# Early weight casts, two accumulator banks, a separate copy of the signed scores, ScalarE normalisations and transposes across head groups in an eight-core two-layer kernel

## The chip, the cores and the metric

The kernel runs as one program on 8 cores of one Trainium2 chip (four cores to a die: 0 to 3 and 4 to 7). The metric is the device time of the slowest core in microseconds (us), the median of several runs. Five engines of a core work side by side, each on its own list of instructions: TensorE (PE: matrix products and transposes), VectorE (DVE), ScalarE (ACT), GpSimd (POOL) and SyncE (SP, which issues most of the DMAs). They are held in step by semaphores alone.

## The reference, cut to what matters

Two layers over 1024 tokens of width 1024, all in float32. The first normalises its input, projects it to many parts, and mixes three branches: a pooling mixer, a sparse attention and a short convolution, each weighted with a gate; an MLP follows. The second layer has a spatial gating, a sliding-window attention and an attention over a memory. The change lies in the sparse attention and in the gates beside it.

```python
def dsa_attention(q, qi, wi, c, ki):          # 8 heads, latent width 128, k_top = 256
    def block(args):                          # 128 queries at a time
        s = einsum('bqhd,bkd->bqhk', qib, ki)
        score = einsum('bqhk,bqh->bqk', relu(s), wb)
        score = where(causal, score, -inf)
        _, sel = lax.top_k(score, k_top)      # the 256 best keys of each query
        c_sel = c[sel]
        logits = einsum('bqhd,bqkd->bqhk', qb, c_sel) * ATTN_SCALE
        p = softmax(where(valid, logits, -inf))
        return einsum('bqhk,bqkd->bqhd', p, c_sel)

# in hybrid_layer
y_b = attn @ w_b
y_c = short_conv_mixer(cb, cc, cu, conv_w) @ w_c
g = sigmoid(g_raw + b_gate).reshape(B, L, 3, D_MODEL)
m = g[:, :, 0] * y_a + g[:, :, 1] * y_b + g[:, :, 2] * y_c
```

## The kernel before

**Tiling.** Each core computes its own tokens, in two query blocks: block 0 with 912 keys and block 1 with 1040 (`KEYS`). A float32 product is made of three TensorE products over a high and a low half of each operand (`three`: high by high, high by low, low by high). The weights come from memory as panels of 512 KB. SP loads a panel (`raw`), ScalarE casts it to its high half (`ring_hi`, line 1018), GpSimd subtracts for the low half (`ring_lo`, line 2051), and TensorE multiplies with both (`columns`, line 595). A panel's place in the ring is loaded and cast again only when the one before in it is used up, and each engine takes its panels in one fixed order, so a late panel holds up those behind it.

**An order written out by hand.** There is no planner: every engine's order around the attention is spelled out in loops of its own. What the engines share is the list `FILLERS`, 16 weight products that fill TensorE's time beside the attention: four gate tiles (g2 4 to 7), four tiles of the convolution branch (wc 0 to 3) and eight gate tiles (g1 0 to 7). `FILL_FIRST` says how many go ahead of the logits of heads 2 and 3, `FILL_NEXT` how many in all ahead of the first transposes, and `FILL_AT` at which blocks of the attention the others go; the last goes behind it. All accumulate in one bank of the accumulator memory (bank 7), so each waits until ScalarE (`gate_of`, line 1188) or VectorE has read the one before (`open_tile`).

**The search** (lines 1205 to 1213 on ScalarE, 1653 to 1675 on VectorE) finds each query's 256th best score bit by bit in 31 rounds. In a round VectorE counts block 0 and ScalarE counts block 1 with a Sign; VectorE picks the next candidate `cand` from both counts. Other tiles lie beside it. Ahead of it the scores are multiplied in place by a sign per query (`turn_by`), and behind it `choose(b, step)`, eight steps on VectorE, multiplies them back (line 1699) and makes them into a mask that is 0 for a chosen key and very negative for another. Block 0's eight steps run before the attention, block 1's in its first group, one beside each block of keys. The last step needs `unseen`, a 1 MB table that SP loads ahead of panel g2 6.

**The attention** runs in four groups g of four heads each: query block b = g // 2, half of the heads g % 2. A head n = 4g + h is worked as follows. TensorE: `logits(n)` (line 757). VectorE: `mask(n)` adds the mask and finds the maximum (lines 1743 to 1752). ScalarE: `exp(n)` in place, with the row's sum (line 1225). VectorE: `probabilities(n)`, a reciprocal of the sum and a multiplication of the whole row (line 1760). Then for each block r of 128 keys and four heads at once: TensorE `turn(g, r)`, four transposes of the probabilities (line 786); ScalarE `prob_high` (line 1233) and VectorE `prob_low` (line 1765), the halves; TensorE `weigh(g, r)`, three products with the keys. Groups 0 and 1 have 8 blocks, groups 2 and 3 have 9 (`NCH`). At the end of a group ScalarE and VectorE write the halves of its output (`o_hi`, line 1256, `o_lo`, line 1792), which the next group's `weigh(g, 0)` waits for.

The order around one block r of group g is, on TensorE: a filler if `FILL_AT` has one, `turn(g, r + 2)`, `logits` of one head of the next group (r < 4), `weigh(g, r)`. `turn(g, 0)` and `turn(g, 1)` stand ahead of the group's blocks and wait for all four heads' multiplications:

```python
for g in range(4):
    turn(g, 0)                       # waits: prob_done >= 4 * g + 4
    turn(g, 1)
    for r in range(NCH[g]):
        if (g, r) in FILL_AT: filler(FILL_AT[g, r])
        if r + 2 < NCH[g]:    turn(g, r + 2)
        if g < 3 and r < 4:   logits(4 * (g + 1) + r)
        weigh(g, r)
```

On ScalarE a block is fill, `prob_high(g, r + 2)`, `exp` (r of 1 to 4); on VectorE fill, `prob_low(g, r + 2)`, `mask` (r < 4), `probabilities` (r of 2 to 5), and in group 0 one step of `choose(1, r)`. Key 1024 and up of block 1 (the 16 columns called the tail) come from 24 thin products, made in one piece behind `logits(1)` in bank 0 (`TAIL_BANK`) and copied to `tail_s` by ScalarE.

## Time and profile before

| what | value |
|---|---|
| runs shown | 664.51, 670.82, 672.82 us; median 670.82 us |
| the profiled execution | 672.23 us |
| its longest span, from the first to the last instruction | core 1, 670.0 us |
| spans of the other cores | 655.7 (core 3) to 667.0 us (core 0) |
| mean granted clock of TensorE | 0.94 on cores 0 and 1, 0.98 to 0.985 on the others |
| busy share of core 1's span | TensorE 94%, its weight loads 88%, VectorE 68%, GpSimd 62%, ScalarE 58% |
| read from memory | 102.4 MB, 154 GB/s over the span |

All rows are of core 1, the slowest of the profiled execution. Times on the rows are microseconds from the span's start; the span and the time of the execution differ by 2.2 us that lie ahead of the first instruction or behind the last. The clock is the one granted to TensorE, 1.0 being 2.4 GHz and 0.50 being 1.2 GHz. On core 1 the attention lies between 207 and 331 us.

### The profile page before, as it was taken

The numbers are of one execution on the slowest core, as the hardware profiler recorded it, in microseconds if no ns is written. First come the engines' busy times: TensorE is split into PE (matmuls) and PEld (weight loads), VectorE is DVE, ScalarE is ACT, GpSimd is POOL, SyncE is SP. The second block draws the span as 40 slices with busy tenths as digits, with TensorE's granted clock in tenths as the row PEclk, the third lists the DMA queues.
The fourth block names the chain that finished last, engine by engine and source line by source line (L and its number), as shares of the span: only waits on it lengthen the run. The fifth ranks groups of instructions, "written<-read, shape, count | busy, mean of one in ns | idle before, by whom it ended". The sixth has DMA issues, their size and how long they took to land.

```text
span 670.0 us, 12156 instructions; the slowest of 8 cores (655.7 to 670.0 us)
## 1 busy us (share of the span) xinstructions
PE 626.8 (94%) x4632; PEld 591.4 (88%) x4632; DVE 453.1 (68%) x830; ACT 387.3 (58%) x644; POOL 417.5 (62%) x521
## 2 busy tenths in 40 slices
PE   2989999999999899998999999999999999988895
PEld 1889999999999899876899999999999999976683
DVE  3862898889878789877368765765766344436874
ACT  4763776577885546555466563543543654466762
POOL 1345899879994796510494664754655555755684
PEclk9989888888887899998999999999999999999979
DMA  8633344535555353204154458757955566646630
GB/s 262 228 95 95 95 120 133 157 111 177 161 153 170 112 156 96 65 0 126 52 170 161 156 189 261 218 173 167 340 180 142 154 206 189 198 151 222 210 108 32
DMA packets 29009, 103.69 MB, mean 155 GB/s; under 512 B 3332, under 2 KB 3976, under 8 KB 28824
## 3 DMA queue, kind: packets, MB, share of 16 engines
q1 hardware_dynamic: 28056, 99.72, 48.4%
q10 hardware_dynamic: 896, 3.21, 1.5%
q8 instruction: 37, 0.61, 0.4%
q14 instruction: 20, 0.16, 0.1%
HBM read 102.38 MB, written 0.53 MB: 154 GB/s over the span
## 4 chain that ended last, share of the span: by engine, by line
PE 71%; DVE 9%; POOL 6%; DMA 5%; ACT 5%; issue 2%; SPq 1%; POOLq 0%; DVEq 0%; ACTq 0%
PE ps L595 65%; POOL ring_lo L2051 4%; DMA raw<-in_panels 3%; PE ps L657 2%; PE ps L786 2%; ACT ring_hi L1018 2%; DMA raw_more<-in_panels 1%; POOL more_lo L2051 1%; PE ps L715 1%; DVE pt_lo L1765 1%; DMA x_rows<-in_x_rot 1%; DVE logit L1760 1%; DVE logit L1743 1%; DVE x_rows L1459 1%; DVE relu_s L1440 1%
## 5 line engine op out<-in xcount | busy, mean ns | idle before, releaser
L2051 POOL TENSOR_TENSOR ring_lo<-raw,ring_hi 128x256 fp32r<-128x256 f32 (+1 forms) x376 | 310.8, 860 | 166.8 <-ACT ring_hi L1018 166.6
L1018 ACT CAST ring_hi<-raw 128x1024 fp32r<-128x1024 f32 (+1 forms) x127 | 131.0, 1039 | 38.9 <-PE ps L595 30.8
L595 PE MATMUL ps<-xo_hi,ring_hi 128*128 128x256 f32 (+1 forms) x344 | 105.5, 307 | 1.3 <-ACT gate L1188 1.3
L595 PE MATMUL ps<-xo_lo,ring_hi 128*128 128x256 f32 (+1 forms) x344 | 103.9, 302 | 0.0
L595 PE MATMUL ps<-xo_hi,ring_lo 128*128 128x256 f32 (+1 forms) x344 | 103.7, 301 | 0.0
L595 PE MATMUL ps<-hn_hi,ring_hi 128*128 128x256 f32 x352 | 100.4, 285 | 1.2 <-POOL ring_lo L2051 0.9
L595 PE MATMUL ps<-hn_lo,ring_hi 128*128 128x256 f32 x352 | 99.6, 283 | 0.0
L595 PE MATMUL ps<-hn_hi,ring_lo 128*128 128x256 f32 x352 | 99.6, 283 | 0.0
L2051 POOL TENSOR_TENSOR ring_lo<-raw_more,ring_hi 128x256 fp32r<-128x256 f32 (+1 forms) x72 | 57.4, 828 | 43.4 <-ACT ring_hi L1018 43.4
L595 PEld LDWEIGHTS ps<-xo_hi,ring_hi 128*128 128x128 f32 x344 | 73.5, 214 | 4.7 <-issue 4.1
L595 PEld LDWEIGHTS ps<-xo_lo,ring_hi 128*128 128x128 f32 x344 | 73.6, 214 | 0.2
L595 PEld LDWEIGHTS ps<-xo_hi,ring_lo 128*128 128x128 f32 x344 | 73.7, 214 | 0.0
L595 PEld LDWEIGHTS ps<-hn_hi,ring_hi 128*128 128x128 f32 x352 | 67.5, 192 | 2.6 <-POOL ring_lo L2051 1.3
L595 PEld LDWEIGHTS ps<-hn_lo,ring_hi 128*128 128x128 f32 x352 | 67.5, 192 | 0.2 <-issue 0.2
L595 PEld LDWEIGHTS ps<-hn_hi,ring_lo 128*128 128x128 f32 x352 | 67.5, 192 | 0.0
L1408 DVE TENSOR_TENSOR ring_lo<-raw,ring_hi 128x1024 fp32r<-128x1024 f32 (+1 forms) x33 | 43.1, 1307 | 10.0 <-ACT ring_hi L1018 9.8
L595 PE MATMUL ps<-a_hi,ring_hi 128*128 128x256 f32 x176 | 49.8, 283 | 0.0
L595 PE MATMUL ps<-a_lo,ring_hi 128*128 128x256 f32 x176 | 49.8, 283 | 0.0
L595 PE MATMUL ps<-a_hi,ring_lo 128*128 128x256 f32 x176 | 49.8, 283 | 0.0
L1018 ACT CAST ring_hi<-raw_more 128x1024 fp32r<-128x1024 f32 (+1 forms) x33 | 33.3, 1021 | 20.3 <-PE ps L595 14.4
L1210 ACT ACTIVATE tested<-score,cand 128x1040 f32<-128x1040 f32 x31 | 36.1, 1164 | 11.2 <-DVE cand L1670 11.0
L1534 DVE SCALAR_TENSOR_TENSOR score<-relu_s,w_tok,score 128x456 f32<-128x456 f32 (+2 forms) x40 | 35.4, 884 | 6.6 <-ACT relu_s L1139 3.3
(431 smaller groups left out, 1708.1 us busy)
## 6 DMA issues: line engine op xcount, KB each, us to landing
raw<-in_panels SPq DMA_DIRECT2D x137, 512.0 KB, 3.7
raw_more<-in_panels SPq DMA_DIRECT2D x33, 512.0 KB, 4.7
x_rows<-in_x_rot ACTq DMA_DIRECT2D x4, 512.0 KB, 13.8
x_rows<-in_x_rot SPq DMA_DIRECT2D x4, 512.0 KB, 14.1
rows<-in_rows SPq DMA_DIRECT2D x1, 1538.0 KB, 10.0
raw_more<-in_panels SPq DMA_DIRECT2D x4, 384.0 KB, 4.1
raw<-in_panels SPq DMA_DIRECT2D x4, 384.0 KB, 3.7
mem_rows<-in_mem SPq DMA_DIRECT2D x2, 512.0 KB, 4.2
```

What stands on the lines that cost most here:

```text
L595: mm = pe.matmul(out_, a[x], b[y], start=first and i == 0, stop=last and i == 2)
L657: mm = pe.transpose(ps[:, 4 + c % 4, o:o + k], row[:, P * c:P * c + P], ident[0:k, 0:k])
L715: mm = pe.matmul(ps[:, 4 + r, 0:w], a[32 * r:32 * r + 32, hg, P * blk:P * blk + P], kk[32 * r:32 * r + 32, k0:k0 + w], start=i == 0, stop= ...
L786: mm = pe.transpose(ps[0:k, n % 2, P * h:P * h + P], logit[:, g % 2, h, P * r:P * r + k], ident[:, :])
L1018: act.copy(w_parts(p)[0], raw_of(p)).then_inc(whi_done, 1)
L1210: act.activation(part(tested, 1), part(score, 1), ACT.Sign, bias=of(cand, 1), accum_out=of(count, 1)).then_inc(lead_done, 1)
L1408: dve.tensor_tensor(lo, raw_of(p), hi, ALU.subtract).then_inc(wlo_dve, 1)
L1440: dve.tensor_tensor_reduce(squares_junk, x_rows[:, r, :], x_rows[:, r, :], 1.0, 0.0, ALU.mult, ALU.add, ss[:, r:r + 1]).then_inc(row_sq_dv ...
L1459: dve.tensor_scalar(own_rows[:, r - 7, :] if r >= 7 else x_rows[0:n, r, :], x_rows[0:n, r, :], rstd[0:n, r:r + 1], None, ALU.mult).then_in ...
L1534: dve.scalar_tensor_tensor(out=score[:, a:a + w], in0=relu_s[:, r, 0:w], scalar=w_tok[:, blk, h:h + 1], in1=score[:, a:a + w], op0=ALU.mul ...
L1743: o = dve.tensor_tensor_reduce(logit[:, g % 2, h, 0:main], flat(logits_bank(n), main), score[:, SC_AT[b]:SC_AT[b] + main], 1.0, SENT, ALU. ...
L2051: o = pool.tensor_tensor(lo[:, wide * j:wide * j + wide], src[:, wide * j:wide * j + wide], hi[:, wide * j:wide * j + wide], ALU.subtract)
```

## The change

- `FILL_FIRST` goes from 3 to 5 and `FILL_NEXT` from 5 to 6: five fillers ahead of logits(2) and logits(3), one behind them, and none at block 6 of group 0.
- Fillers 1 and 3 accumulate in bank 0 (`OTHER_BANK`), so each of the first five waits for the filler before the last; from filler 5 on there is one bank again. The tail's products move to bank 1 and come in four pieces, two heads behind each of fillers 1 to 4, and ScalarE copies them between exp(1) and exp(2).
- The casts of panels g2 6 and g2 7 are issued in two of the last three search rounds; SP loads `unseen` ahead of wc 0, two panels later.
- The signed scores have a buffer of their own (`signed_s`), which the search reads; `score` stays as it was, and line 1699 goes.
- ScalarE multiplies a row by the reciprocal (`normalised`, counted by `prob_act`) for head 2 and for heads 4 to 15; VectorE multiplies heads 0, 1 and 3 and still makes all reciprocals.
- VectorE does `probabilities` ahead of `mask` in a block, not behind it; its part of the first five fillers goes between `probabilities(0)` and `mask(2)`.
- A block turns the one two further on also across the end of a group (`two_on`): turn(g + 1, 0) and turn(g + 1, 1) stand ahead of weigh of group g's last two blocks, and ScalarE's and VectorE's halves likewise. turn(g, 0) waits for `prob_done` 3 and `prob_act` 4g + 1.

The diff, without the semaphore's declaration, the place of the new buffer and the changed counts in `choose`:

```diff
-FILL_BANK = 7
-FILL_FIRST, FILL_NEXT = 3, 5
-FILL_AT = [(0, r) for r in range(7)] + [(1, 0), (2, 0), (3, 3)]
+FILL_BANK, OTHER_BANK, IN_OTHER = 7, 0, (1, 3)
+FILL_FIRST, FILL_NEXT = 5, 6
+FILL_AT = [(0, r) for r in range(6)] + [(1, 0), (2, 0), (3, 3)]
...
-STEP_BANK, TAIL_BANK = 2, 0
+STEP_BANK, TAIL_BANK = 2, 1
...
+        signed_s = place("signed_s", [P, sum(KEYS)], F32, XROWS + 24 * D)
...
-            return FILL_BANK if key in FILLERS else BANK_OF[key]
+            if key in FILLERS:
+                return OTHER_BANK if FILLERS.index(key) in IN_OTHER else FILL_BANK
+            return BANK_OF[key]
...
+        def by_act(n):
+            return n == 2 or n >= 4
...
+        def two_on(g, r):
+            return (g, r + 2) if r + 2 < NCH[g] else (g + 1, r + 2 - NCH[g])
...
-                    if PANELS[p] == ("g2", 6):
+                    if PANELS[p] == ("wc", 0):
...
-                        if n == 0:
-                            has_left(LAST_IN[FILL_BANK])
-                        before = FILLERS[n - 1] if n else None
+                        if n < 2:
+                            before = LAST_IN[bank_of(key)]
+                        else:
+                            before = FILLERS[n - 2 if n <= IN_OTHER[-1] + 1 else n - 1]
...
-                        pe.wait_ge(prob_done, 4 * g + 4)
+                        pe.wait_ge(prob_done, 3)
+                        pe.wait_ge(prob_act, 4 * g + 1)
                     if n == 0:
+                        has_left(FILLERS[IN_OTHER[-1]])
+                    if n == 1:
                         pe.wait_ge(tail_read, 1)
-                        has_left(LAST_IN[1])
...
-                has_left(LAST_IN[TAIL_BANK])
-                for h in range(HEADS):
+                def tail(h):
                     mm = three(ps[:, TAIL_BANK, META * h:META * h + META], [a[:, h, P:OWN] for a in (q_hi, q_lo)], [a[:, T - META:T] for a in (c_hi, c_lo)], True, True)
-                mm.then_inc(tail_full, 1)
...
-                for key in FILLERS[:FILL_FIRST]:
+                for n, key in enumerate(FILLERS[:FILL_FIRST]):
                     filler(key)
+                    if n == 1:
+                        has_left(LAST_IN[TAIL_BANK])
+                    if n:
+                        tail(2 * n - 2)
+                        tail(2 * n - 1)
                 logits(2)
                 logits(3)
                 for key in FILLERS[FILL_FIRST:FILL_NEXT]:
                     filler(key)
+                turn(0, 0)
+                turn(0, 1)
                 for g in range(4):
-                    turn(g, 0)
-                    turn(g, 1)
                     for r in range(NCH[g]):
                         if (g, r) in FILL_AT:
                             filler(FILL_AT[g, r])
-                        if r + 2 < NCH[g]:
-                            turn(g, r + 2)
+                        if CH0[g] + r + 2 < CH0[4]:
+                            turn(*two_on(g, r))
...
-                    act.activation(part(tested, 1), part(score, 1), ACT.Sign, bias=of(cand, 1), accum_out=of(count, 1)).then_inc(lead_done, 1)
-                    prepare(min(PANEL_AT["cb", 0] + 1 + PACE * i // 10, PANEL_AT["wa", 3] + 2))
+                    act.activation(part(tested, 1), part(signed_s, 1), ACT.Sign, bias=of(cand, 1), accum_out=of(count, 1)).then_inc(lead_done, 1)
+                    prepare(min(PANEL_AT["cb", 0] + 1 + PACE * i // 10, PANEL_AT["wa", 3] + 2 + min(2, max(0, i + 3 - TOP_BIT))))
...
-                act.wait_ge(tail_full, 1)
-                act.copy(tail_s[:, :, :], ps[:, TAIL_BANK, 0:HEADS * META].rearrange("p (h k) -> p h k", h=HEADS)).then_inc(tail_read, 1)
-
                 for key in FILLERS[:FILL_FIRST]:
-                    fill(key, HOME - 2)
+                    fill(key)
...
+                def normalised(n):
+                    g, h = divmod(n, 4)
+                    nk = KEYS[g // 2]
+                    act.wait_ge(inv_done, n + 1)
+                    act.activation(logit[:, g % 2, h, 0:nk], logit[:, g % 2, h, 0:nk], ACT.Copy, scale=inv_sum[:, g % 2, h:h + 1]).then_inc(prob_act, 1)
...
+                    if h == 1:
+                        act.wait_ge(tail_full, 1)
+                        act.copy(tail_s[:, :, :], ps[:, TAIL_BANK, 0:HEADS * META].rearrange("p (h k) -> p h k", h=HEADS)).then_inc(tail_read, 1)
                     if h == 2:
-                        fill(FILLERS[FILL_FIRST], HOME - 2)
-                for key in FILLERS[FILL_FIRST + 1:FILL_NEXT]:
-                    fill(key)
+                        fill(FILLERS[FILL_FIRST])
+                normalised(2)
+                prob_high(0, 0)
+                prob_high(0, 1)
                 for g in range(4):
-                    prob_high(g, 0)
-                    prob_high(g, 1)
                     for r in range(NCH[g]):
                         if (g, r) in FILL_AT:
                             fill(FILL_AT[g, r])
-                        if r + 2 < NCH[g]:
-                            prob_high(g, r + 2)
+                        if CH0[g] + r + 2 < CH0[4]:
+                            prob_high(*two_on(g, r))
                         if g < 3 and 1 <= r < 5:
                             exp(4 * (g + 1) + r - 1)
+                        if g < 3 and 2 <= r < 6:
+                            normalised(4 * (g + 1) + r - 2)
...
-                    dve.tensor_scalar(part(score, b), part(score, b), of(turn_by, b), None, ALU.mult).then_inc(signed, 1)
+                    dve.tensor_scalar(part(signed_s, b), part(score, b), of(turn_by, b), None, ALU.mult).then_inc(signed, 1)
...
-                        dve.tensor_scalar(x, x, of(turn_by, b), None, ALU.mult).then_inc(done, 1)
...
+                    if by_act(n):
+                        return
...
-                for h in range(4):
+                mask(0)
+                mask(1)
+                probabilities(0)
+                for key in FILLERS[:FILL_FIRST]:
+                    fill(key)
+                for h in (2, 3):
                     mask(h)
-                    if h:
-                        probabilities(h - 1)
+                    probabilities(h - 1)
                 probabilities(3)
-                for key in FILLERS[:FILL_NEXT]:
+                for key in FILLERS[FILL_FIRST:FILL_NEXT]:
                     fill(key)
+                prob_low(0, 0)
+                prob_low(0, 1)
                 for g in range(4):
-                    prob_low(g, 0)
-                    prob_low(g, 1)
                     for r in range(NCH[g]):
                         if (g, r) in FILL_AT:
                             fill(FILL_AT[g, r])
-                        if r + 2 < NCH[g]:
-                            prob_low(g, r + 2)
+                        if CH0[g] + r + 2 < CH0[4]:
+                            prob_low(*two_on(g, r))
+                        if g < 3 and 2 <= r < 6:
+                            probabilities(4 * (g + 1) + r - 2)
                         if g < 3 and r < 4:
                             mask(4 * (g + 1) + r)
```

## Rows read from the trace of the kernel before

**Rows 1.** Spans and mean granted clocks of two cores.

```profile
core 1: 670.0 us, clock 0.940
core 2: 663.1 us, clock 0.982
```

**Rows 2.** The page: the chain that ended last, shares by engine.

```profile
PE 71%; DVE 9%; POOL 6%; DMA 5%; ACT 5%; issue 2%; SPq 1%; POOLq 0%; DVEq 0%; ACTq 0%
```

**Rows 3.** TensorE's waits, 210 to 330 us: total us, times, longest us.

```profile
PE ps L786 <- DVE pt_lo L1765: 2.2, 3, 1.0
PE ps L595 <- DVE pt_lo L1765: 2.1, 4, 1.0
PE ps L595 <- ACT gate L1188: 2.0, 3, 0.7
```

**Rows 4.** Windows: us, busy PE, PEld, DVE, ACT, POOL; PEclk, DMA share, GB/s.

```profile
215.00:216.00 1.00, 1.00 (x7) 1.00 (x7) 1.00 (x3) 0.08 (x1) 0.84 (x1) 0.50 1.21 270
...
233.00:234.00 1.00, 0.66 (x5) 0.69 (x6) 0.17 (x1) 1.00 (x2) 1.00 (x2) 0.81 0.00 0
...
288.00:289.00 1.00, 0.30 (x1) 0.30 (x2) 0.96 (x4) 0.93 (x3) 0.00 (x0) 1.00 0.00 0
...
314.00:315.00 1.00, 0.80 (x5) 0.80 (x5) 0.75 (x2) 0.00 (x0) 0.00 (x0) 0.50 0.84 193
```

**Rows 5.** The chain of waits, 205 to 330 us: start us, us, what.

```profile
236.60 0.87 PE ps L786 x8
...
265.43 0.45 PE ps L786 x4
...
266.51 0.68 DVE pt_lo L1765
...
267.30 0.71 DVE logit L1760
...
271.43 1.66 DVE score L1724
...
318.50 3.53 PE ps L595 x27
```

**Rows 6.** Timeline of ScalarE: start us, us, instruction, [idle before, releaser].

```profile
234.14 1.98 ACT L1018 CAST ring_hi<-raw 128x1024 fp32r<-128x1024 f32 x2
...
306.85 1.16 ACT L1225 ACTIVATE logit<-logit,neg_max 128x1040 f32<-128x1040 f32 x1 [0.69 <-DVE neg_max L1752]
307.92 0.19 ACT L1225 ACTIVATION_READ_ACCUMULATOR logit<-logit,neg_max 128x1 f32 x1
308.01 0.57 ACT L1233 CAST pt_hi<-ps 128x512 fp32r<-128x512 f32 x1
...
312.83 1.07 ACT L1233 CAST pt_hi<-ps 128x512 fp32r<-128x512 f32 x2
```

**Rows 7.** Timeline of VectorE.

```profile
212.95 0.69 DVE L1699 TENSOR_SCALAR score<-score,turn_by 128x912 f32<-128x912 f32 x1
...
290.21 0.76 DVE L1760 TENSOR_SCALAR logit<-logit,inv_sum 128x1040 f32<-128x1040 f32 x1
...
304.52 0.68 DVE L1765 TENSOR_TENSOR pt_lo<-ps,pt_hi 128x512 fp32r<-128x512 f32 x1
305.12 1.21 DVE L1743 CUSTOM_DVE_ANT_0 logit<-ps,score 128x1024 f32<-128x1024 f32 x1
```

**Rows 8.** Timeline of TensorE, the first block of group 2.

```profile
291.89 0.36 PE L595 MATMUL ps<-xo_hi,ring_hi 128*128 128x256 f32 x1
...
294.82 0.60 PE L786 MATMUL ps<-ident,logit 128*128 128x128 f32 x4
295.17 0.48 PE L595 MATMUL ps<-c_hi,q_hi 128*128 128x512 f32 x1
...
296.65 0.39 PE L595 MATMUL ps<-pt_hi,ck_hi 128*128 128x512 f32 x1
...
297.35 0.60 PE L786 MATMUL ps<-ident,logit 128*128 128x128 f32 x4
```

## What the change was predicted to do

> **What bounds the kernel now.** Read first the spans of the cores: the last one decides, and it is core 1, 7 us behind core 2, with a mean granted clock of 0.94 against 0.98 [rows 1]. Then the chain of waits over the whole span: 71% of it is TensorE, so a microsecond in which TensorE idles or runs slowly is a microsecond of the result, unless a later stage makes it up [rows 2]. After the attention (from 331 us) the chain is TensorE again, so I pass every change through to the end, one to one.
>
> Inside the attention, 210 to 330 us on core 1, TensorE's named waits are 6.3 us: 2.0 for gates that free the one filler bank (three times), 4.3 for the low halves of the probabilities, at the ends of the head groups [rows 3]. The windows of one microsecond show a second loss: clock 0.50, that is the 1.2 GHz level, at 215 and again at 314 us, and 0.81, between the two levels, until 234 us [rows 4]. The 0.50 at 215 comes right behind the 24 thin tail products (16 columns each); it lasts for about four such windows, 3.6 us, and costs 3.6 x (1 - 0.50 / 0.81) = 1.4 us. The 0.50 at 314 comes behind a stretch in which TensorE waited for VectorE.
>
> The chain in the attention then tells three stages apart. In group 0 it is TensorE alone. At the end of group 0 it passes through VectorE: the last head's multiplication at 267.30 and the choice of block 1's keys, which ends at 271.43 + 1.65 = 273.1. At the end of groups 1 and 2 it alternates between TensorE and VectorE's multiplications (the one that ends group 1 is at 290.21) [rows 5, 7].
>
> **What the change costs, part by part.** All on core 1, against its profiled execution of 672.2 us (span 670.0 and 2.2 around it); the median shown is 670.8, 1.4 below. Times inside a stage count from its first filler.
>
> *Casts in the search.* Two casts, 1.98 together [rows 6], enter the last search rounds. ScalarE's Sign is half of each round and waits for them; part of them fits into its gaps, so I take half, 1.0. The signing pass over block 0 that goes is 0.69 long [rows 7]. So the first mask is 0.3 us later: hidden, since on this core TensorE still has fillers then. Bounds 0 and +1. The loads of the two panels leave from behind the 1 MB mask, and the casts leave the gates' path: that is what lets the second bank work. Signing block 1 back (the same line over 1040 columns) goes too; it lies in group 0 beside TensorE.
>
> *Two banks, spread tails.* The three gate waits go: -2.0 [rows 3]. The thin products come in sixes between fillers, so the 0.50 at 215 us should not come: -1.4.
>
> *One filler fewer behind the products.* Before, two fillers stand between logits(3) and the first turn; now one, as five go ahead. The chain from the end of logits(2): mask, head 1's multiplication, mask(3), exp(3), reciprocal, multiplication: 0.3 to start + 1.2 + 0.8 + 1.6 (1.73 in the rows, from the mask at 305.12 to the exp at 306.85) + 1.2 + 0.2 + 0.7 to 1.2, about 6.3 us [rows 6, 7]. TensorE has logits(3), 1.4, and a filler, 3.2, between its 2.93 at full clock and 2.93 / 0.81 = 3.6: 4.6 [rows 8]. New stall 1.7. Stage sum -2.0 - 1.4 + 1.7 = **-1.7** (bounds -0.5 and -3.4). The turn then comes about a microsecond later than at 236.6 [rows 5], with a filler more done.
>
> *Group 0.* That filler is missing at r = 6, where it covered the last normalisation. Turn(0,7) runs at 265.43, prob_low at 266.51, head 7's reciprocal 0.2 before 267.30 [rows 5]. ScalarE now multiplies. An exp of 1040 columns takes 1.16, and the next instruction starts 1.16 behind it, of which 0.09 is the accumulator read [rows 6]; so I price the new normalisation at 1.07 from start to start, 1.16 to the result, and 0.1 less for 912 columns. It ends near 268.4; TensorE was free at 266.5. Turn(1,0), which now stands ahead of weigh(0,6), waits 2.0 us and both products behind it. Then two turns and two products, 2.1, give 270.5. Before, filler(1,0) began at 271.8 with 2.9 of filler in it, that is 268.9 without. **+1.7** (0 if all heads were ready; 2.2).
>
> *Group 1.* Choose steps 6 and 7 now queue behind prob_low of turn(1,0) and turn(1,1), so the choice ends near 274.3 instead of 273.1; o_hi, a cast, a gate, prob_high and prob_low stand ahead of mask(8), and exp(8) starts near 279.1. From there ScalarE sets the pace: prob_high 0.48 (two take 1.07), exp 1.16, normalisation 1.07 make 2.71 for each block, where TensorE needs 0.35 (turn) + 1.48 (logits) + 0.70 (product) = 2.53 [rows 6, 8]. Behind exp(8) the normalisations start at 3.4, 6.1 and 8.8; the last has to wait for prob_high, prob_low (0.60) and a reciprocal (0.2) and starts at 11.3, done at 12.5, so at 291.6. VectorE's last multiplication ended at 290.21 + 0.76 = 290.97 [rows 7]. But then the two products of the old order were done; in the new one turn(2,0) holds weigh(1,6) and weigh(1,7) back: 2.1 of work instead of 0.8. Filler(2,0) starts at 293.8 in place of 291.89 [rows 8], while the filler less of group 0 is worth 2.9: 4.8 lost over both groups, **+3.1** here. TensorE stands idle 5.7 us ahead of turn(2,0).
>
> *Groups 2 and 3.* By the same walk the last normalisation ends 19.6 behind filler(2,0); two turns and two products make 22.0; turn(3,2) goes at once, weigh(3,0) waits for o_hi and o_lo (1.7), weigh(3,2) comes at 25.8. Before it was 318.50 - 291.89 = 26.6 [rows 5, 8]. **-0.8**: here the early turns pay, as group 3 begins without a filler.
>
> *Clock.* The 5.7 us pause is longer and emptier than the one ahead of 314 us, behind which the rows show 0.50 for 3.5 us. Half of the clock lost while the filler runs: **+1.5** (0 to 1.7).
>
> Sum: -1.7 + 1.7 + 3.1 - 0.8 + 1.5 = +3.8. That is 676.0 for an execution like the profiled one, and 670.8 + 3.8 = **674.6** for the median. A change of 2% (13.4 us), about what a measurement of this kernel can tell from no change, is far outside.
>
> The row that speaks for the sign is the price of one multiplication: 0.76 on VectorE, some 1.16 on ScalarE [rows 6, 7]. The Trainium skill, ScalarE: Activation LUTs, section Rules for kernel authors, says that multiplications belong on VectorE. By it thirteen moved multiplications cost 13 x 0.4 = 5 us of engine time, by the walk 3.8 of the end, since part of it is hidden.
>
> **Rivals.**
>
> A, the other side: the last normalisation of a group comes before TensorE reaches the next group's turn, and the early turns hide all. Group 1 would then be TensorE's work, about 17.3 instead of 20.1 (-2.8), group 0 loses only its present gaps (-0.4), group 2 saves some 4.5, the stage ahead 1.7: -9.4, 661.4. It decides at the block's pace on ScalarE: 2.71 against 2.53. For it: VectorE is relieved of 13 multiplications and both signing passes, and was at 3.1 a block (prob_low 0.60, mask 1.6, multiplication 0.86), more than ScalarE will be. Against: the serial hand-over, prob_high, prob_low, reciprocal, normalisation, which ends 5 us after TensorE arrives. Half of that is thinkable: 669.
>
> B: the clock. If TensorE falls to 0.50 at each pause (ahead of turn(0,0) and at the ends of groups 0 and 2 too), two more times 1.5: 677.6, to 681 if 0.81 also lasts through group 0. Against: in 288 to 291 us it idled about 1.5 us and stayed at 1.0. The Trainium skill, TensorE: Matmul & The Clock Gate, section Part 1, says that the throttled clock is the default and activity releases it; it would let every longer pause be paid twice, which rows at 314 us bear out and those at 288 do not.
>
> C: no core is held at 0.81 in an execution. Then cores like core 2 are last, at 663.1 [rows 1]; there the stage ahead is bound by the search and the masks, and gains more (some 3.6 instead of 1.7): 664.5, the lowest run shown, + 1.9 = 666.4. That is a matter of the execution, not of the change.
>
> D: the banks bring nothing, because the fillers wait for weights instead: 674.6 + 2.0 = 676.6; inside the forecast's range.
>
> **How the numbers follow.** Forecast (with D) 0.45, its own range 671 to 679. A 0.2, B 0.2, C 0.15. The range 661 to 681 takes in A and leaves out A together with C, and the worse end of B. Over 2% faster (below 657.4) needs A and C at once: 0.03. Over 2% slower (above 684.2) needs B with the low clock through the whole attention: 0.04. Within 2%: 0.93.
>
> **What would show it.** Right: no gate wait between fillers and no 0.50 behind the search; an idle TensorE of 1 to 2.5 us ahead of the first turn and of turn(1,0), 4 us or more ahead of turn(2,0), each released by ScalarE's normalisation; the chain through ScalarE where it went through VectorE's multiplications; weigh(3,0) closer behind group 2. Wrong: normalisations far from 1.1 us, a group 1 shorter than 20.1, or a first turn at 236 with six fillers done.

## The result and the profile after

| | median, us | runs |
|---|---|---|
| before | 669.5 | 664.5 to 672.8, 4 runs |
| changed | 678.1 | 673.8 to 681.9, 4 runs |

The ratio is 1.0151, 95% interval 1.0111 to 1.0192: the changed kernel is 1.1 to 1.9% slower, about 10 us, where 674.6 and +3.8 us were forecast. The ratio is taken over fast runs alone, so it lies above the quotient of the two medians, which differ by 8.6 us. A second timing on another chip gave 1.0143 (1.0068 to 1.0218).

Spans and clocks of three cores of the changed kernel:

```profile
core 0: 677.2 us, clock 0.931
core 1: 676.4 us, clock 0.932
...
core 3: 668.0 us, clock 0.975
```

Core 0 is now the last, core 1 (670.0 in [rows 1]) close behind it, with the same clock of 0.81 until 235 us as before; I compare core 1 with core 1. Core 3, whose clock was hardly held, went from 655.7 to 668.0: the loss isn't bound to the cores held at 0.81.

The page's chain by engine, and TensorE's waits between 205 and 340 us on core 1:

```profile
PE 73%; DVE 8%; ACT 6%; POOL 5%; DMA 4%; issue 3%; SPq 1%; POOLq 0%; DVEq 0%; ACTq 0%
```

```profile
PE ps L801 <- ACT logit L1249: 6.8, 2, 4.1
PE ps L801 <- issue: 1.9, 1, 1.9
PE ps L801 <- DVE logit L1788: 1.2, 1, 1.2
PE ps L608 <- DVE o_lo L1824: 0.9, 1, 0.9
```

The gate waits and the waits for low halves of [rows 3], 6.3 us, are gone; in their place stand 10.8 us, nearly all ahead of the first turn of a group (line 801, which was 786). Line 1249 is ScalarE's new multiplication. The row that says "issue" (idle time for which the view names no releaser) is the same wait ahead of turn(1,0): ScalarE's row at 267.76 is the last head's multiplication, 1.06 long.

The chain at the end of groups 1 and 2 on core 1 (start us, us, what):

```profile
288.57 0.46 ACT pt_hi L1256
...
289.06 0.68 DVE pt_lo L1793
289.73 0.08 DVE inv_sum L1784
...
289.84 1.17 ACT logit L1249
...
291.10 1.09 PE ps L801 x4
292.18 1.28 PE ps L608 x3
293.46 0.85 PE ps L801 x4
...
317.08 1.09 PE ps L801 x4
318.16 1.28 PE ps L608 x3
...
321.78 0.70 DVE o_lo L1824
...
322.62 0.93 PE ps L608 x3
```

This is the hand-over prob_high, prob_low, reciprocal, normalisation, and behind it two turns and two products: the four transposes at 291.10 take 1.09 where four took 0.44 at full clock. The windows of one microsecond on core 1 (columns as in [rows 4]) show why:

```profile
215.00:216.00 1.00, 1.00 (x9) 1.00 (x9) 1.00 (x5) 0.00 (x0) 0.00 (x0) 0.81 1.02 266
...
288.00:289.00 1.00, 0.00 (x0) 0.00 (x0) 0.00 (x0) 1.00 (x2) 0.00 (x0) 1.00 0.00 0
289.00:290.00 1.00, 0.00 (x0) 0.00 (x0) 0.75 (x2) 0.19 (x2) 0.00 (x0) 0.66 0.00 0
290.00:291.00 1.00, 0.00 (x0) 0.00 (x0) 0.00 (x0) 1.00 (x1) 0.00 (x0) 0.50 0.00 0
...
298.00:299.00 1.00, 1.00 (x7) 1.00 (x7) 0.00 (x0) 0.00 (x0) 1.00 (x3) 0.50 0.00 0
...
318.00:319.00 1.00, 1.00 (x4) 0.81 (x4) 0.33 (x2) 0.59 (x1) 0.00 (x0) 0.50 1.08 262
...
325.00:326.00 1.00, 1.00 (x5) 0.77 (x4) 0.69 (x1) 0.00 (x0) 0.00 (x0) 0.50 0.00 0
```

The 0.50 at 215 us of [rows 4] is gone, as was expected of the spread tails; no run has the spread tails alone. But TensorE stands still from 287 to 291 us, its clock falls to 0.50 (the 1.2 GHz level) within that pause and stays there until 299, through most of filler(2,0). The same comes at 317 and lasts, with an interruption, until 326.

The other cores show more of it. The wait ahead of the first turn is 1.2 us on cores 0 and 1 and 2.8 to 3.3 us on the other six, and behind it the clock falls to 0.50 on those six. The wait ahead of turn(1,0) is 1.9 us on all eight cores; behind it the clock falls to 0.50 on cores 2, 5 and 7 and stays at 1.00 on the others. Behind the pauses at the ends of groups 1 and 2 it falls on all eight. Core 2 behind its first two pauses:

```profile
229.00:230.00 1.00, 1.00 (x6) 1.00 (x6) 0.97 (x2) 0.09 (x1) 0.29 (x1) 0.50 0.04 16
...
263.00:264.00 1.00, 1.00 (x4) 0.70 (x4) 0.65 (x2) 0.32 (x1) 0.37 (x1) 0.50 0.00 0
```

The stages on core 1, by the starts of their first products in TensorE's timeline (us):

| start of | before | changed | what the stage ahead lost |
|---|---|---|---|
| filler(0,0) | 237.47 | 237.96 | 0.5, with one filler (3.0) more done: -2.5 |
| filler(1,0) | 271.76 | 271.50 | -0.8, with one filler fewer: +2.2 |
| filler(2,0) | 291.89 | 295.82 | +4.2 |
| first product of wb | 331.08 | 339.31 | +4.3 |

Sum +8.2 at 339 us. At the end of the span core 1 has +6.4. What came back lies about where the kernel before waits for low halves of weight panels: between 339 and 600 us its TensorE waits 2.0 us in all for `ring_lo`, and the changed kernel's not at all. So the loss was not passed on one to one.

### The profile page after: what moved, and what is told of

The parts are those of the page before. It is cut to its first block, busy times and chain, and to the rows that moved or that the text cites. A ratio compares the mean times of both kernels' runs of the same rounds, so it can differ in the third digit from the quotient of the medians.

```text
span 677.2 us, 12154 instructions; the slowest of 8 cores (665.6 to 677.2 us)
## 1 busy us (share of the span) xinstructions
PE 630.6 (93%) x4632; PEld 594.8 (88%) x4632; DVE 437.5 (65%) x815; ACT 400.4 (59%) x657; POOL 413.0 (61%) x521
## 4 chain that ended last, share of the span: by engine, by line
PE 73%; DVE 8%; ACT 6%; POOL 5%; DMA 4%; issue 3%; SPq 1%; POOLq 0%; DVEq 0%; ACTq 0%
PE ps L608 67%; POOL ring_lo L2083 5%; DMA raw<-in_panels 3%; PE ps L801 2%; PE ps L670 2%; DVE score L1561 2%; ACT ring_hi L1038 1%; DMA x_rows<-in_x_rot 1%; ACT logit L1242 1%; ACT logit L1249 1%; PE ps L728 1%; DVE logit L1769 1%; DVE x_rows L1486 1%; POOL more_lo L2083 1%; DVE relu_s L1467 1%
## 5 line engine op out<-in xcount | busy, mean ns | idle before, releaser
L2083 POOL TENSOR_TENSOR ring_lo<-raw,ring_hi 128x256 fp32r<-128x256 f32 (+1 forms) x376 | 306.8, 849 | 179.7 <-ACT ring_hi L1038 179.6
L1793 DVE TENSOR_TENSOR pt_lo<-ps,pt_hi 128x512 fp32r<-128x512 f32 (+1 forms) x34 | 23.3, 687 | 36.0 <-ACT pt_hi L1256 36.0
L1230 ACT ACTIVATE tested<-signed_s,cand 128x1040 f32<-128x1040 f32 x31 | 36.0, 1162 | 10.5 <-DVE cand L1697 10.4
```

The costliest lines, as they stand in the source:

```text
L1230: act.activation(part(tested, 1), part(signed_s, 1), ACT.Sign, bias=of(cand, 1), accum_out=of(count, 1)).then_inc(lead_done, 1)
L1793: dve.tensor_tensor(pt_lo[0:k, n % 3, :], ps[0:k, n % 2, :], pt_hi[0:k, n % 3, :], ALU.subtract).then_inc(ptlo_done, 1)
L2083: o = pool.tensor_tensor(lo[:, wide * j:wide * j + wide], src[:, wide * j:wide * j + wide], hi[:, wide * j:wide * j + wide], ALU.subtract)
```

## The experiments

Each ran beside the kernel before on its chip, so ratios to it are compared. There were four chips: e1 to e4 on one, e5 to e8 on a second, e9 to e11 on a third, e12 on a fourth. The changed kernel was not run on the chip of e1 to e4, so their distance from it goes across chips. The attention loop is the stretch from the start of filler(0,0) to the first product of wb, less 3.0 us where one filler more stands in it. It is given for the slowest core and as the median of the eight cores. The clock of each core is in it.

| kernel | ratio to before | interval | loop, slowest core, us | loop, median core, us |
|---|---|---|---|---|
| before | 1 | | 90.6 | 90.6 |
| changed, on two chips | 1.0151, 1.0143 | 1.0111 to 1.0192, 1.0068 to 1.0218 | 101.2, 100.2 | 101.3, 100.2 |
| e1 order back | 1.0086 | 1.0058 to 1.0114 | 96.9 | 97.0 |
| e2 multiplications back | 1.0053 | 1.0029 to 1.0077 | 99.1 | 98.2 |
| e3 both back | 1.0043 | 1.0020 to 1.0066 | 95.3 | 95.2 |
| e4 pauses filled with idle work | 1.0031 | 1.0008 to 1.0054 | 97.4 | 94.9 |
| e6 before, one filler moved | 1.0079 | 1.0049 to 1.0109 | 96.4 | 94.9 |
| e7 banks, tails, casts, scores alone | 0.9993 | 0.9966 to 1.0019 | 89.5 | 91.0 |
| e8 changed, two fillers moved | 0.9974 | 0.9946 to 1.0002 | 93.5 | 92.0 |
| e9 changed, cover at every pause | 0.9972 | 0.9933 to 1.0012 | 90.3 | 90.3 |
| e10 as e9, last reciprocal early | 0.9907 | 0.9873 to 0.9941 | 85.5 | 85.5 |
| e11 as e10, VectorE multiplies | 0.9917 | 0.9887 to 0.9947 | 87.5 | 86.0 |
| e12 as e10, order back | 0.9895 | 0.9867 to 0.9922 | 86.8 | 86.8 |

**Undoing the two parts of the attention (e1 to e3).** The edit of e1, which is made in the same way for `prob_high` and `prob_low`:

```diff
+                    if g:
+                        turn(g, 0)
+                        turn(g, 1)
                     for r in range(NCH[g]):
...
-                        if CH0[g] + r + 2 < CH0[4]:
-                            turn(*two_on(g, r))
+                        if r + 2 < NCH[g]:
+                            turn(g, r + 2)
```

> The changed kernel with one part undone: turn(g+1, 0) and turn(g+1, 1), and their halves on ScalarE and VectorE, stand behind the last two products of group g again. Theory (the loss comes from the pauses at the group ends, in which the early turns hold two products back, and from the half clock behind them): the pause at the end of group 1 shrinks from 4.1 us to about 2.7 and that at the end of group 2 from 2.7 to about 1.3, the half clock behind them gets shorter; about 3 us less than the changed kernel, near 675. Rival 1 (the loss is ScalarE's slower multiplications alone, whatever the order): within 1 us of the changed kernel, 677 to 679. Rival 2 (the early turns pay at the start of group 3, as I predicted): slower than the changed kernel by 1 us or more.

The edit of e2 (ScalarE's calls of `normalised` go too):

```diff
-            return n == 2 or n >= 4
+            return False
...
-                        pe.wait_ge(prob_done, 3)
-                        pe.wait_ge(prob_act, 4 * g + 1)
+                        pe.wait_ge(prob_done, 4 * g + 4)
```

> The changed kernel with one part undone: VectorE multiplies all sixteen heads by the reciprocal, ScalarE none; the early turns stay. Theory (order and multiplications each carry a part): the last multiplication of group 1 comes about 1.5 us earlier, a pause of 2 to 3 us stays ahead of turn(2,0) because VectorE is the pace again; 674, 4 us less than the changed kernel. Rival 1 (multiplications on ScalarE are all of the loss): back to the kernel before with the gain ahead of the attention, 667 to 669, no pause above 1 us. Rival 2 (VectorE had been the tighter engine, so that ScalarE's help pays): slower than the changed kernel.

e3 has both edits.

> The changed kernel with both parts undone, so that early casts, two banks, spread tails, the copy of the signed scores and one filler fewer in group 0 remain. Theory: the gain ahead of the attention (2.5 us between the first turn's filler and before) stays, group 0 loses about 1.5 by the missing filler, group 1 is as before: 668 to 670, 1 us below the kernel before. Rival (the half clock of TensorE or the front part itself is what costs): 673 or more.

With the turns back the ratio falls from 1.0151 to 1.0086, about 4 us, near what the theory said. The two intervals meet, but the loop is 96.8 to 98.6 us on the eight cores of e1, where the changed kernel has 99.0 to 102.7 over both chips; so rival 2, my own earlier step, falls. With the multiplications back on VectorE the ratio falls by about 1%, while the median loop is 2 to 3 us shorter. The chain of e2 (core 5) at the end of group 1:

```profile
284.15 0.68 DVE pt_lo L1789
284.82 0.08 DVE inv_sum L1780
...
284.93 0.77 DVE logit L1784
...
285.75 0.66 PE ps L800 x4
```

turn(2,0) stands 285.75 - 266.61 = 19.1 us behind filler(1,0) here and 291.10 - 271.50 = 19.6 in the changed kernel; before it was 291.04 - 271.76 = 19.3. The pause is there with either engine (3.7 us in e2's waits): ScalarE's dearer multiplication is 0.3 to 0.5 us of it. The rest of what e2 gains is not explained. The two parts do not add: with the multiplications already back, e3 puts the turns back as well and gains 0.1% over e2 on the same chip, with intervals that overlap, though its median loop is 3.0 us shorter.

e3 contradicts its theory: with both undone the kernel is still 0.4% above before, not below it. In its timeline (core 4) filler(2,0) stands 289.16 - 264.99 = 24.2 us behind filler(1,0), against 20.1 before, though the order and the multiplications of group 1 are those of before. The filler that group 0 lacks is the next to suspect.

**The filler alone (e6).** The kernel before with one edit:

```diff
-FILL_FIRST, FILL_NEXT = 3, 5
-FILL_AT = [(0, r) for r in range(7)] + [(1, 0), (2, 0), (3, 3)]
+FILL_FIRST, FILL_NEXT = 3, 6
+FILL_AT = [(0, r) for r in range(6)] + [(1, 0), (2, 0), (3, 3)]
```

> The kernel BEFORE with one part of the change alone: the filler at block 6 of group 0 goes behind logits(3) instead (three there in place of two, FILL_NEXT 6). Theory: the filler was cover for VectorE's choice of block 1's keys; the front gets 3.0 us longer, group 0 3.0 shorter, and group 1, where TensorE now meets the choice unfinished, 3 to 4 longer, as in the run with both other parts undone (24.2 us from the filler at (1,0) to that at (2,0) against 20.1): 0.4 to 0.6% slower than before. Rival (a filler can stand anywhere ahead of the choice's end, its move costs nothing, as my sum of -1.7 and +1.7 says): within 0.2% of before.

The chain on core 6 from the last multiplication of group 0 on:

```profile
270.05 0.70 DVE logit L1760
270.74 1.70 DVE equal L1717
...
272.46 1.67 DVE score L1720
...
274.15 1.25 DVE score L1724
...
277.45 0.66 PE ps L786 x4
...
295.82 4.55 PE ps L595 x24
```

0.8% from moving one filler: about 5 us. The choice of block 1's keys ends at 275.4, 3.7 us behind the start of filler(1,0) at 271.74; before it was 273.1, 1.3 behind. TensorE reaches turn(1,2) too soon and waits 2.6 (2.6 or 2.7 on all eight cores, where the longest such wait before is 1.0); from there its chain runs through VectorE, and behind the pause at the end of group 1 the clock is halved (filler(2,0) takes 4.55 here). The theory's 0.4 to 0.6% was too low, its rival is out. Group 0 lacks the same filler in the changed kernel.

**The front alone (e7).** e3 with `FILL_FIRST, FILL_NEXT = 3, 5`, `(0, r) for r in range(7)` and the tail products in two pieces of four heads.

> The changed kernel with order, normalisations and counts of fillers as before (three ahead of logits(2), two behind logits(3), seven in group 0): what is left is the two casts in the search, the second bank, the tail products in two pieces, and the copy of the signed scores. Theory (these parts pay, the rest of the change costs): no wait for a gate between the first fillers and no 0.50 clock at their start, 2 to 3 us below the kernel before, ratio 0.995 to 0.998. Rival (the casts lengthen the search by as much as the banks save): ratio 0.999 to 1.003.

0.9993 with 1 inside the interval: inconclusive between theory and rival, and no gain of 2 us. On its slowest core (core 4, whose clock is 1.00 there) the gates no longer appear among the waits, but this does, ahead of logits(2), and its windows follow:

```profile
PE ps L608 <- DVE row_max L1773: 3.3, 1, 3.3
```

```profile
220.00:221.00 1.00, 0.00 (x0) 0.00 (x0) 1.00 (x1) 0.00 (x0) 1.00 (x2) 1.00 0.94 348
...
223.00:224.00 1.00, 1.00 (x4) 0.76 (x3) 0.93 (x5) 0.88 (x3) 0.11 (x1) 0.50 0.00 0
```

This core, which is not held at 0.81, is through its fillers while VectorE still works on the choice of block 0 (until 221.2 us), and it pays that pause with the clock as well. That the casts cost what the banks save isn't shown; that the first fillers are no longer what bounds such a core is.

**The clock (e4).** The changed kernel with products of no use in three of its four pauses, all but the one ahead of turn(0,0):

```diff
+                IDLE = {(0, 6): 7, (1, 6): 16, (2, 7): 10}
...
+                        if (g, r) in IDLE:
+                            has_left(LAST_FILL[g])
+                            for _ in range(IDLE[g, r]):
+                                pe.matmul(ps[:, FILL_BANK, 0:BANK], q_hi[:, 0, 0:P], c_hi[:, 0:BANK], start=True, stop=True)
                         if CH0[g] + r + 2 < CH0[4]:
                             turn(*two_on(g, r))
```

> The changed kernel with work of no use put into TensorE's three pauses: 7, 16 and 10 products of 512 columns into the fillers' bank ahead of turn(1,0), turn(2,0) and turn(3,0), so that TensorE arrives at its wait at about the same time but has been at work; nothing else is moved. It adds work and takes none away. Theory (the pauses cost twice, the second time by the half clock behind them): turns as late as now, but the granted clock stays at 1.0 from 286 to 330 us, filler(2,0) takes 3.0 us instead of 4.8, and the way from turn(2,0) to filler(2,0) 2.6 instead of 4.7; 6 to 7 us less than the changed kernel, 671 to 672. Rival (the low clock has nothing to do with the pauses): clock at 0.50 as now and the time the same or up to 1 us longer, 678 to 679.

Its chain and two windows on core 4:

```profile
283.85 1.36 PE ps L851 x6
285.21 0.49 issue
285.70 0.63 PE ps L801 x4
286.33 0.70 PE ps L608 x3
287.03 0.44 PE ps L801 x4
287.47 3.92 PE ps L608 x27
```

```profile
287.00:288.00 1.00, 1.00 (x8) 0.70 (x6) 0.68 (x1) 0.50 (x1) 0.00 (x0) 1.00 0.00 0
...
289.00:290.00 1.00, 1.00 (x11) 1.00 (x10) 0.69 (x1) 0.92 (x1) 0.00 (x1) 1.00 0.00 0
```

turn(2,0) is as late as in the changed kernel: 285.70 - 266.10 = 19.6 us behind filler(1,0). From it to filler(2,0) pass 2.6 us in place of 4.7, at clock 1.0, and filler(2,0) takes 3.1 in place of 4.8. With 33 products that nobody reads the ratio is 1.0031 in place of 1.0143 and 1.0151, some 7 us across chips, and the median loop is 5.3 to 6.4 us shorter. So the pause is paid twice, the second time by the clock behind it. The theory missed in one place: the clock was to stay at 1.0 up to 330 us, but on this core it falls again at the end of group 2, to 0.81 at 312 us and 0.50 from 313 to 315. Of the Trainium skill, TensorE: Matmul & The Clock Gate, section Part 1, the sentence that the throttled state is the default and activity releases it agrees with the rows of the changed kernel: on core 1 the clock came back only behind work, at 299 us.

**Fillers at the pauses (e8).**

```diff
-FILL_AT = [(0, r) for r in range(6)] + [(1, 0), (2, 0), (3, 3)]
+FILL_AT = [(0, r) for r in range(6)] + [(1, 0), (1, 6), (2, 7)]
```

> The changed kernel with two fillers put where its pauses are: the one at block 0 of group 2 goes to block 6 of group 1, ahead of turn(2,0), and the one at block 3 of group 3 to block 7 of group 2, ahead of turn(3,0). Theory (the pauses and the half clock behind them are the loss): the pause ahead of turn(2,0) falls from 4.1 us to 1 or 1.5, that ahead of turn(3,0) goes, the granted clock stays at 1.0 from 290 to 330 us; 5 to 7 us less than the changed kernel, 0.4 to 0.7% over the kernel before. Rival (the last normalisation moves along with the filler, ScalarE being the pace): the pauses stay as they are and TensorE waits elsewhere, within 1 us of the changed kernel.

> The changed kernel itself, unaltered, so that the runs beside it have it on the same chip. All theories: about 1.5% over the kernel before, with the pauses of 1.2 to 3, 1.9, 4.1 and 2.7 us ahead of the first turns of the four groups as in its first profile; on a chip that holds more cores below full clock somewhat less than 1.5%.

e5 is the changed kernel beside it: 1.0143, e8 0.9974. One line takes the whole loss away, 1.7% or 11 us, more than the 5 to 7 expected. The wait ahead of turn(2,0) falls from 4.1 to 1.28 us, and behind it the clock stays at 1.00 on all eight cores. The chain of core 4 shows the wait:

```profile
281.33 3.52 PE ps L608 x27
284.85 1.28 issue
286.12 0.63 PE ps L801 x4
286.75 0.70 PE ps L608 x3
```

The clock does not stay at 1.00 throughout, as the theory had it: on core 4 it is 0.50 behind the 1.9 us ahead of turn(1,0), which nothing covers in e8, and again from 310 to 312 us.

**Cover everywhere, and what the parts are then worth (e9 to e12).** e9 takes e8's two places and e7's counts of fillers. e10 adds, on VectorE, and in the same way `normalised` ahead of `prob_high` on ScalarE:

```diff
+                        if g < 3 and r == 5:
+                            probabilities(4 * (g + 1) + r - 2)
                         if CH0[g] + r + 2 < CH0[4]:
                             prob_low(*two_on(g, r))
-                        if g < 3 and 2 <= r < 6:
+                        if g < 3 and 2 <= r < 5:
                             probabilities(4 * (g + 1) + r - 2)
```

> The changed kernel with cover at every pause: three fillers ahead of logits(2) and two behind logits(3) as in the kernel before (tail products in two pieces), one at each of blocks 0 to 6 of group 0, and the last three at (1,0), (1,6) and (2,7), ahead of turn(2,0) and turn(3,0). ScalarE's normalisations and the early turns stay. Theory (fillers at the pauses decide, the place of the multiplication little): no pause ahead of turn(0,0) over 1 us, none ahead of turn(1,0), about 1.2 ahead of turn(2,0); 2 to 4 us less than the run with two fillers moved, 0.5 to 0.8% below the kernel before. Rival (what the front gains group 0 loses, as in my first sum): the same as the run with two fillers moved, 0.2 to 0.3% below before.

> As the run beside it with cover at every pause, and at block 5 of each group the last head's reciprocal goes ahead of prob_low on VectorE and its normalisation ahead of prob_high on ScalarE, which takes the hand-over prob_high, prob_low, reciprocal, normalisation apart. Theory: the pause of 1.2 us ahead of turn(2,0) goes, since the last normalisation ends 1.2 to 1.8 us earlier; another 0.5 to 1.5 us less, 0.6 to 1.0% below the kernel before. Rival (the pause only goes to weigh(1,7), which waits for the prob_high now behind the normalisation): within 0.5 us of the run beside it.

> As the run with cover and early reciprocals, but VectorE multiplies all heads, as before; early turns and fillers at the pauses stay. Theory (with the pauses covered, VectorE's load decides group 1, at 3.1 us a block with the multiplication, and ScalarE's help pays): pauses in group 1, 1 to 3 us slower than the run with ScalarE's normalisations. Rival (the multiplication costs less on VectorE, 0.76 against 1.15 us, so it belongs there whatever the order): 1 us or more faster than that run.

> As the run with cover and early reciprocals, but the next group's first two turns, and their halves, stand behind the old group's last two products again. Theory (under cover the early turns pay, since the products then run beside the halves of the next group's first blocks): TensorE waits for those halves at the start of groups 1 to 3, 1 to 1.7 us each; 3 to 4 us more than with the early turns, 0.995 to 0.997 of the kernel before. Rival (the fillers at the pauses and the early reciprocals are the whole of it): the same as with the early turns, 0.989 to 0.993.

e9, 0.9972, is nearer its rival than its theory: cover in front adds nothing that can be measured to e8. e10 is the first that is clearly below before, 0.9907. TensorE's waits in the attention on core 6 of e10 are down to these, and none is ahead of the first turn of a group:

```profile
PE ps L608 <- DVE row_max L1773: 1.5, 1, 1.5
PE ps L608 <- DVE o_lo L1830: 0.9, 1, 0.9
PE ps L801 <- DVE pt_lo L1797: 0.2, 1, 0.2
```

The step from e9 to e10 is larger than expected, though the two intervals overlap. The traces show why. In e9 the wait ahead of turn(2,0) is 1.9 us on every core, not the 1.2 expected, and on seven of the eight the clock falls to 0.50 behind it, as on core 0:

```profile
283.00:284.00 1.00, 0.00 (x0) 0.00 (x0) 0.00 (x0) 1.00 (x1) 0.00 (x0) 1.00 0.00 0
...
287.00:288.00 1.00, 1.00 (x3) 0.73 (x3) 0.37 (x1) 0.59 (x1) 0.94 (x2) 0.50 0.00 0
```

In e10 that wait is gone, the clock stays at 1.00 through the loop on all eight cores, and the loop is 85.5 us on each of them, 4.8 less than the median of e9. The early reciprocal saves the pause and the half clock behind it.

e11 and e12 undo the two parts of the change once more, now under cover: 0.9917 and 0.9895, not to be told from e10 by the ratios. In the loop, where e10 has 85.5, VectorE's multiplications cost 0.4 us on six cores (the other two have 87.5, with the clock at 0.50 for some 3 us near the end), and the old order costs 1.2 to 1.3 us on every core. So neither theory nor rival of e11 is shown, and the theory of e12, 3 to 4 us, falls. By exclusion, what brings 1% are the two fillers at the group ends and the early reciprocal; the kernel before with these alone was not run. e10, e11 and e12 are all below both kernels.

## Why the prediction was right or wrong

- **Side and range.** Slower was right, and 678.1 lies inside 661 to 681 and inside the forecast's own 671 to 679; but +3.8 us was forecast, and the medians moved by 8.6. The changes of the stages were forecast as -1.7, +1.7, +3.1 and +0.7 (-0.8 with the clock's +1.5); core 1 shows -2.5, +2.2, +4.2 and +4.3.
- **Two banks, spread tails, one filler fewer behind the products.** As forecast on core 1: no gate wait, no 0.50 at 215 us, a pause of 1.2 us ahead of the first turn where 1.7 was priced. On cores that aren't held this stage was taken to gain more (rival C); there the pause ahead of the first turn is 2.8 to 3.3 us and brings the low clock, and e7, last on such a core, has a pause of 3.3 us ahead of logits(2) and no gain that can be measured.
- **Group 0.** The wait of 2.0 us ahead of turn(1,0) is 1.9. The two turns and two products behind it were priced at 2.1 us and take 2.6 (268.91 to 271.50), which is the 0.5 that this stage lost beyond the forecast. That the missing filler also delays the choice of block 1's keys was in the walk, with an end near 274.3 (in the rows 273.84). The walk did not show how much a moved filler costs by itself: 5 us in the old order (e6).
- **Group 1.** turn(2,0) was expected at 291.6 and stands at 291.10; the idle time ahead of it was to be 5.7 and is 4.1, since TensorE got there a microsecond later. That the early turns hold two products back is borne out by e1. The reason given for the sign, 0.76 against 1.16 us for a multiplication, was wrong in weight: it is 0.3 to 0.5 us at the end of group 1, and under cover ScalarE's multiplications are no loss (e10 against e11). What the Trainium skill, ScalarE: Activation LUTs, section Rules for kernel authors, says on multiplications agrees with the single rows here (1.16 on ScalarE, 0.76 on VectorE). The 5 us worked out by it are not in the time.
- **Clock, the step that failed.** It was priced at +1.5 (0 to 1.7), for one filler behind one pause. The rows of core 1 show more: 1.7 in filler(2,0), 2.1 in the two turns and two products ahead of it (4.7 against e4's 2.6), and between 317 and 327 five windows at 0.50 and two at 0.73 and 0.57, 3.2 us, of which the kernel before had 1.6 already (from 314 to 318). That is 1.7 + 2.1 + 1.6 = 5.4, 3.9 more than priced, of a miss of 8.2 - 3.8 = 4.4. The remaining misses nearly cancel, by luck: -0.8 in front, +0.5 in group 0, -1.0 in group 1 and +1.8 behind it, each without the clock.
- **Rival B** (the clock at each pause, chance 0.2, 677.6 us) came nearest. On cores 0 and 1, the last ones, the clock fell behind two of the four pauses, the ends of groups 1 and 2; on cores 2, 5 and 7 behind all four.
- **Groups 2 and 3.** The last normalisation came as worked out: turn(3,0) stands 21.26 behind filler(2,0), less the 1.68 of the slow filler 19.58, where 19.6 was forecast. The -0.8 behind it fell: the turns and products that should have run early ran at half the clock, and weigh(3,0) waited for o_lo all the same. (The 26.6 took its two ends from two views; by the timeline alone it is 318.26 - 291.89 = 26.4, which makes the term -0.6.) Under cover the early turns save 1.2 to 1.3 us of the loop for the whole kernel (e10 against e12).
- **Rival A** (early turns hide all) is out, by the 6.8 us of waits. **Rival C** is out: in the run of 673.8, the lowest of the changed kernel, no core has a mean clock under 0.965, and 666.4 was forecast for such a run. **Rival D** is out: no wait for weights shows among TensorE's waits between 205 and 335 us on any core.
- **One to one to the end.** Of the 8.2 us at 339 us, 6.4 are left at the end of the span on core 1.

## What to carry to other kernels

When filler work is moved, ask for each place what it covers besides its own length: one filler taken from the end of group 0 cost 5 us, two put ahead of the waits won 11. Price a pause of TensorE at its length plus the work that may follow it at half the clock, and test that by filling the pause with useless products before reordering anything. Look at all cores for it, since the same pause of 1.9 us was followed by the low clock on some cores and not on others. Moving a multiplication to the dearer engine cost little by itself here; order the reciprocal and the last multiplication ahead of the next halves first.

## What was not expected of the hardware

- On core 1 the clock fell to 0.50 within a pause that the waits give as 4.1 us and once more behind one of 2.7 (0.81 in the window at 316 us, 0.50 at 317), while in the kernel before it stayed at 1.0 at 288 us, where TensorE was busy for 0.30 of the window.
- The length of the pause alone does not tell whether the clock falls: behind 1.9 us ahead of turn(1,0) it fell on three of the changed kernel's eight cores, and behind 1.9 us ahead of turn(2,0) on seven of e9's eight.
- On core 1 it stayed at 0.50 from 290 to 299 us although TensorE was busy in every window from 292 on: 4.8 us for a filler that takes 3.0 at full clock.
- With 33 additional products the kernel was about 7 us shorter, compared across chips (e4).
